# Six weight pieces instead of four on the first token tile of two projections

### What is the reference?

```
for i in range(2):                      # second block
    h = rms_norm(x, norm_pre[i])
    if i == 0:                          # gmlp_mixer
        proj = h @ w_in                 # 1024 x 6144, phase "gin"
        ... layer norm, spatial product, gates ...
        y = gated @ w_out               # 2048 x 1024, phase "gout"
    else:                               # dilated_attention_mixer
        proj = h @ w_in                 # 1024 x 10240, phase "din"
        ... rope, three dilated windows, gate ...
        y = gated @ w_out               # 1024 x 1024, phase "dout"
    x = x + rms_norm(y, norm_post[i])
```

### Which lines change?

The first two pieces of `gin` and of `din` get places for their split weights outside the ring (columns 4096 to 8191 of `work`). On tile 0 PE now takes six pieces (four of chunk 0, two of chunk 1), then the same six on tile 1. Tile 1's turning on PE stands before the fifth piece instead of before the fourth. On DVE the order in the tail becomes: split of piece 0, rows of tile 0, splits of pieces 1 and 2, the second tile's output, split of piece 3, `normalise` of tile 1, split of piece 4, rows of tile 1; before, all three first splits stood ahead of tile 0's rows. ACT splits piece 4 ahead of tile 1's rows.

```diff
+EXTRA_BLOCKS = {("gin", 0, 0): (4096, 5120, 6144, 7168), ("din", 0, 0): (4096, 5120, 6144, 7168)}
+EXTRA = {(ph, c, pair + i): at[2 * i:2 * i + 2] for (ph, c, pair), at in EXTRA_BLOCKS.items() for i in range(2)}
+RING = [p for p in SPLITS if p not in EXTRA]
+RING_AT = {p: n for n, p in enumerate(RING)}
+WIDE = {"gin": 6, "din": 6}
+SECOND_TURNED = {"gin": ("gin", 1, 0), "din": ("din", 1, 0)}
...
+        def w_slot(p):
+            if p in EXTRA:
+                return tuple(work_r[:, at:at + 2 * NC].rearrange("p (k n) -> p k n", k=2) for at in EXTRA[p])
+            s = RING_AT[p] % SPLIT
+            return w_hi[:, s, :, :], w_lo[:, s, :, :]
...
+                    if ph in WIDE and c == 0:                      # PE, project
+                        for tt in tts:
+                            for p in pieces_of(ph)[:WIDE[ph]]:
+                                if p == SECOND_TURNED[ph] and tt == tts[0]:
+                                    norm_turns(ph, 1)
+                                if tt == tts[0]:
+                                    weights(p)
+                                for k in range(2):
+                                    product(ph, p[1], p, k, tt)
...
-                    if i >= SPLIT:                                 # ACT, split_until
-                        act.wait_ge(*used_last(SPLITS[i - SPLIT]))
+                    if p in RING_AT and RING_AT[p] >= SPLIT:
+                        act.wait_ge(*used_last(RING[RING_AT[p] - SPLIT]))
...
-                split_until(first + SPLIT)                         # ACT, end_of
+                split_until(first + SPLIT + (len(tts) == 2))
...
                 if len(tts) == 2:                                  # DVE, end_of
                     normalise(following, 0)
+                    split_until(first + 1)
+                    norm_tile(following, 0)
                 if len(tts) == 4:
                     norm_tile(following, 0)
                 split_until(first + SPLIT - 1)
-                if len(tts) == 2:
-                    norm_tile(following, 0)
                 process_tile(ph, 1, tts[-1])
                 split_until(first + SPLIT)
                 if len(tts) == 2:
                     normalise(following, 1)
+                    split_until(first + SPLIT + 1)
                 for tt in tiles_of(following)[1:]:
                     norm_tile(following, tt)
```

More of the change, by code:

```diff
@@ L283, in first_then_second_block @@
         h_lo = sb("h_lo", [P, 4096], F32R)
+        with nc.sbuf_tensor("work_r", [P, WORK_W], F32R) as work_r:
+            pass
         work = sb("work", [P, WORK_W])
@@ L760, in product @@
                 kt = p[2] * 2 + k
-                s = SPLIT_AT[p] % SPLIT
+                high, low = w_slot(p)
                 if kt == 0:
@@ L772, in product @@
                 at = k_tile(ph, c, kt)
-                pe.matmul(bank, hT(h_hi, ph, at, tt), w_lo[:, s, k, lo:lo + w], start=first, stop=False)
-                pe.matmul(bank, hT(h_lo, ph, at, tt), w_hi[:, s, k, lo:lo + w], start=False, stop=False)
-                mm = pe.matmul(bank, hT(h_hi, ph, at, tt), w_hi[:, s, k, lo:lo + w], start=False, stop=last)
+                pe.matmul(bank, hT(h_hi, ph, at, tt), low[:, k, lo:lo + w], start=first, stop=False)
+                pe.matmul(bank, hT(h_lo, ph, at, tt), high[:, k, lo:lo + w], start=False, stop=False)
+                mm = pe.matmul(bank, hT(h_hi, ph, at, tt), high[:, k, lo:lo + w], start=False, stop=last)
                 if last:
@@ L803, in project @@
                         continue
+                    if ph in WIDE and c == 0:
[7 more added lines that the diff above has]
+                                    product(ph, p[1], p, k, tt)
+                        if between:
+                            between(c)
+                        continue
                     if c == 0 and pairs <= SPLIT:
@@ L820, in project @@
                         if p in ending:
+                            continue
+                        if ph in WIDE and p in pieces_of(ph)[:WIDE[ph]]:
+                            if after_piece:
+                                after_piece((p, 0))
+                                after_piece((p, 1))
                             continue
@@ L1125, in split_until @@
                     act.wait_ge(*landed[PIECE_AT[p] % RAW].seen(p))
-                    if i >= SPLIT:
-                        act.wait_ge(*used_last(SPLITS[i - SPLIT]))
-                    act.activation(w_hi[:, i % SPLIT, :, :], raw[:, PIECE_AT[p] % RAW, :, :], ACT.Copy) \
+                    if p in RING_AT and RING_AT[p] >= SPLIT:
+                        act.wait_ge(*used_last(RING[RING_AT[p] - SPLIT]))
+                    act.activation(w_slot(p)[0], raw[:, PIECE_AT[p] % RAW, :, :], ACT.Copy) \
                         .then_inc(*weights_hi.at(p))
@@ L1162, in end_of @@
                 following, tts = FOLLOWING[ph], tiles_of(ph)
+                first = SPLIT_AT[(following, 0, 0)]
                 for tt in tts[:-1]:
@@ L1165, in end_of @@
                     squares_of(tt)
-                first = SPLIT_AT[(following, 0, 0)]
                 if len(tts) == 4:
@@ L1736, in split_until @@
                     dve.wait_ge(*weights_hi.seen(p))
-                    dve.tensor_tensor(w_lo[:, i % SPLIT, :, :], raw[:, PIECE_AT[p] % RAW, :, :],
-                                      w_hi[:, i % SPLIT, :, :].bitcast(F32), ALU.subtract).then_inc(*weights_lo.at(p))
+                    high, low = w_slot(p)
+                    dve.tensor_tensor(low, raw[:, PIECE_AT[p] % RAW, :, :], high.bitcast(F32), ALU.subtract).then_inc(*weights_lo.at(p))
                 at[0] = max(at[0], n)
```

### What did one profiled run look like?

One profiled execution on the slowest core, in us unless ns is written; L12 is line 12 of the kernel. 1 busy time (PEld: TensorE's weight loads), 2 busy tenths in 40 slices (PEclk: granted clock), 3 DMA queues, 4 the chain that ended last, 5 costly groups with the idle time before them and its releaser, 6 DMA issues.

```text
span 1192.6 us, 16740 instructions
## 1 busy us (share of the span) xinstructions
PE 1114.8 (93%) x5877; PEld 892.2 (75%) x5877; DVE 724.9 (61%) x1320; ACT 600.0 (50%) x1176; POOL 262.1 (22%) x324
## 2 busy tenths in 40 slices
PE   5989999998989989999897999999799999999997
PEld 1667677777778777787686887888688887888886
DVE  3487877777764665743456586664655646455543
ACT  3345554444862456645654644453554455544552
POOL 2582521182006151221202031000122202021101
PEclk8999999999999999999999999999899999999999
DMA  8856453425013232232206756556366664444301
GB/s 330 171 177 198 127 157 111 136 88 156 21 56 111 71 119 76 74 92 67 70 2 204 247 155 196 156 176 195 112 206 176 193 182 128 133 124 124 124 1 53
DMA packets 79289, 157.92 MB, mean 132 GB/s; under 512 B 5792, under 2 KB 6088, under 8 KB 78952
## 3 DMA queue, kind: packets, MB, share of 16 engines
q1 hardware_dynamic: 75880, 147.41, 40.0%
q0 software_dynamic: 3328, 9.46, 3.4%
HBM read 153.73 MB, written 3.11 MB: 132 GB/s over the span
## 4 chain that ended last, share of the span: by engine, by line
PE 77%; DVE 10%; ACT 5%; issue 3%; POOL 3%; DMA 2%; SPq 0%; DVEq 0%; POOLq 0%; ACTq 0%
PE bank L773 18%; PE bank L775 18%; PE bank L774 18%; PE bank L922 5%; PE bank L897 4%; PE bank L907 3%; PE bank L999 3%; DVE w_lo L1737 2%; PE bank L972 2%; PE bank L984 2%; POOL small L1539 2%; PE bank L793 2%; DVE work L1757 2%; ACT w_hi L1128 1%; DMA work<-in_w_ada_dram 1%
## 5 line engine op out<-in xcount | busy, mean ns | idle before, releaser
L773 PE MATMUL bank<-w_lo,h_hi 128*128 128x512 f32 (+1 forms) x1152 | 458.0, 398 | 26.7 <-DVE h_lo L1806 10.0
L775 PE MATMUL bank<-w_hi,h_hi 128*128 128x512 f32 (+1 forms) x1152 | 443.6, 385 | 0.0
L774 PE MATMUL bank<-w_hi,h_lo 128*128 128x512 f32 (+1 forms) x1152 | 443.3, 385 | 0.0
L1737 DVE TENSOR_TENSOR w_lo<-raw,w_hi 128x1024 fp32r<-128x1024 f32 x224 | 286.5, 1285 | 169.3 <-ACT w_hi L1128 168.1
L1128 ACT ACTIVATE w_hi<-raw 128x1024 fp32r<-128x1024 f32 x224 | 235.9, 1058 | 268.5 <-PE bank L775 228.2
L773 PEld LDWEIGHTS bank<-w_lo,h_hi 128*128 128x128 f32 x1152 | 219.8, 191 | 76.0 <-issue 27.9
L775 PEld LDWEIGHTS bank<-w_hi,h_hi 128*128 128x128 f32 x1152 | 219.2, 190 | 44.2
L774 PEld LDWEIGHTS bank<-w_hi,h_lo 128*128 128x128 f32 x1152 | 220.1, 191 | 38.5
L922 PE MATMUL bank<-work,stage 128*128 128x128 f32 x640 | 90.3, 281 | 0.0
L1725 POOL TENSOR_TENSOR stage<-stage 128x512 f32<-128x512 f32 x24 | 42.4, 1786 | 217.8 <-DVE stage L551 217.8
L922 PEld LDWEIGHTS bank<-work,stage 128*128 128x128 f32 x640 | 81.6, 197 | 0.9 <-issue 0.4
(11 more groups left out here) (177 smaller groups left out, 1113.9 us busy)
## 6 DMA issues: line engine op xcount, KB each, us to landing
raw<-in_b_w_in_dram SPq DMA_DIRECT2D x80, 512.0 KB, 3.7
raw<-in_w_in_dram SPq DMA_DIRECT2D x56, 512.0 KB, 3.9
raw<-in_a_w_in_dram SPq DMA_DIRECT2D x48, 512.0 KB, 4.3
raw<-in_w_ada_dram SPq DMA_DIRECT2D x32, 512.0 KB, 3.7
work<-in_w_ada_dram SPq DMA_DIRECT2D x16, 512.0 KB, 11.4
raw<-in_w_out_dram SPq DMA_DIRECT2D x16, 512.0 KB, 3.5
raw<-in_a_w_out_dram SPq DMA_DIRECT2D x16, 512.0 KB, 3.5
raw<-in_b_w_out_dram SPq DMA_DIRECT2D x8, 512.0 KB, 3.5
```

Of the source, the lines that this page charges most:

```text
L773: pe.matmul(bank, hT(h_hi, ph, at, tt), w_lo[:, s, k, lo:lo + w], start=first, stop=False)
L774: pe.matmul(bank, hT(h_lo, ph, at, tt), w_hi[:, s, k, lo:lo + w], start=False, stop=False)
L775: mm = pe.matmul(bank, hT(h_hi, ph, at, tt), w_hi[:, s, k, lo:lo + w], start=False, stop=last)
L1737: dve.tensor_tensor(w_lo[:, i % SPLIT, :, :], raw[:, PIECE_AT[p] % RAW, :, :], w_hi[:, i % SPLIT, :, :].bitcast(F32), ALU.subtract).then_i ...
```

### How long did it take before?

| | before |
|---|---|
| median of 3 runs | 1196.97 us (1193.67 to 1198.55) |
| profiled execution | 1194.44 us, its span 1192.6 us |
| PE busy | 1114.8 us (93%) |
| DVE busy | 724.9 us (61%) |
| ACT busy | 600.0 us (50%) |
| L773, all PE waits on DVE's h_lo (L1806) | 10.0 us |
| DVE split of one piece (L1737), mean | 1285 ns, 224 times |
| ACT split of one piece (L1128), mean | 1058 ns, 224 times |
| PE in the chain that ended last | 77% |

### Faster or slower?

The edit cost 0.83% of the run time.

| | before | after |
|---|---|---|
| median | 1196.30 us (4 runs, 1193.67 to 1198.55) | 1206.42 us (4 runs, 1203.47 to 1207.95) |
| profiled execution, its span | 1194.44 us, 1192.6 us | 1205.54 us, 1203.7 us |
| ratio, 95% interval | | 1.0083, 1.0064 to 1.0102 |

The account below looks back on a forecast made before the run. The prediction took PE to be bound by what feeds it at both starts. To the kernel before it added 0 us for the gating and 2 us for the dilated projection: likeliest 1199 us, range 1192 to 1203.

Parts of the forecast that it names:

- PE starts tile 0 about 2.2 us sooner: Both starts: moving two of three splits behind tile 0's rows starts PE about 2.2 us sooner, without bringing later work forward.
- PE stands for the fourth piece and about 3 us for the sixth: Both starts: PE waits for DVE's split of piece 3, then about 3 us for piece 5, split behind tile 1's rows.
- piece 5's split about 1.9 us behind the point at which PE went on before: Each start: piece 5's split comes about 1.9 us after the point where PE previously continued; one term of the lateness sum.
- the 1.2 us of the sum: Each start: tile 1's rows come about 1.2 us later, with piece 4 split ahead of them and PE turning tile 1 later.
- the one piece already done (1.4 us): Each start: credit of 1.4 us taken off the lateness, for one piece PE has already done.
- 1 to 2 us: Each start: predicted net lateness to the end of six pieces on both tiles, 1 to 2 us.
- The 0 us added for the gating start: Gating start: lateness of 1 to 2 us set against about 1.6 us of half clock possibly not recurring; 0 us added.
- the 1.6 us of half clock after the 1.98 us stand: Gating start: about 1.6 us lost at half clock after tile 1's stand in the kernel before, regained if it does not recur.
- The 2 us added for the dilated start: Dilated start: 2 us added, from lateness of 1 to 2 us; a new 3 us stand might also bring half clock.
- The upper end of 1203 us: Whole kernel: slow end of the predicted range 1192 to 1203 us; slower by over 0.5% had chance 0.08.

### Why was the prediction wrong?

The forecast was 1199 us, 2 us above the kernel before, with 1203 as its upper end. The kernel took 1206.42 us against 1196.30, 10.1 us more. The main cause is the sixth piece: ACT and DVE split it behind tile 1's rows, while PE asks for it on tile 0, one piece after tile 1 is turned. PE then stands idle for it, 3.17 us at the gating start and 2.65 us at the dilated one. With this one split moved ahead of tile 1's rows on both engines, and nothing else, the kernel took 1195.60 us (1196.98 for the kernel before beside it), and the whole loss of 10.1 us was gone. The forecast saw this stand coming; what failed is its price.

Below, a stand is time in which PE is idle before a piece, half clock is a granted clock of 0.50, and the lag is how much later a product starts than the same one in the trace of the kernel before.

- That PE starts tile 0 about 2.2 us sooner, and that this is not the end of the chain: right. The first stand fell from 3.43 to 1.17 us at the gating start, at the dilated start the lag fell from 3.85 to 1.70 us, and the new order alone, with four pieces as before, took 1197.67 us against 1196.98: nothing gained, since the second tile's output, squares and normalise come no sooner.
- That PE stands for the fourth piece and about 3 us for the sixth: right in the places and, for the sixth, in the length. The reading that PE came for the fourth piece in the kernel before right when its split ended (851.8 us) was off: PE still had the turning of tile 1 to do and took that piece at 853.76 us. In the changed kernel it stood 2.56 and 3.49 us for it. With five pieces on the first tile instead of six that stand stayed (3.5 us at the dilated start) and the kernel took 1198.02 us, so by itself it cost little.
- The term "piece 5's split about 1.9 us behind the point at which PE went on before" (piece 5 is the sixth, counted from 0): at the gating start this came out, 2.0 us (658.95 less the lag of 2.97, against 654.02). At the dilated start it was 4.7 us (865.11 less 3.85, against 856.58). PE came out of the fourth piece's stand at half clock (0.50 from 855 to 860 us), turned tile 1 in 1.91 us instead of 1.03, and tile 1's rows were ready 2.6 us later instead of the 1.2 us of the sum. These 4.7 us less the one piece already done (1.4 us), and about 1.6 us more for the slow matmuls behind the sixth piece's stand (an estimate: eight of them, each some 0.2 us longer than at full clock), make the 4.9 us by which the lag grew over the six pieces (3.85 to 8.77). The forecast had 1 to 2 us.
- The 0 us added for the gating start: this term of the sum was mis-sized. It rested on the 1.6 us of half clock after the 1.98 us stand not coming again. It came again: after the stand of 3.17 us the window from 660 to 665 us had a granted clock of 0.66. The change at the gating start alone took 1199.66 us, a ratio of 1.0027 (1.0009 to 1.0044) to the kernel before, or 3.2 us.
- The 2 us added for the dilated start: this is the larger miss. The change there alone took 1204.56 us, a ratio of 1.0068 (1.0053 to 1.0084), or 8.1 us. Two things were missing from the 2 us. The first is half clock after the stands, which the text held possible but left out of the sum. With 14 and 11 spare matmuls put into the two stands, so that PE worked where it had stood, the clock stayed at 1.00 from 850 to 870 us, the lag grew by 1.3 us over the six pieces, within the forecast, and the kernel took 1203.83 us, 2.6 us less (the intervals of the two overlap). The second was never thought of. Six pieces hold all six places until tile 1 has had them, two in the extra block and four in the ring. ACT, and behind it DVE, cannot split the seventh until the third, the first of the ring, has had its last product on tile 1, as ACT's waits from 855 to 880 us in the changed kernel show (in all, times, longest):

```profile
ACT w_hi L1163 <- PE bank L793: 9.5, 3, 8.9
```

  DVE, idle 8.64 us for that split, comes to the finished chunk's rotations late. PE later waits 1.4 us for a bank that they hold and 0.5 us for a turning. Over the four pieces behind the block the lag grew by 2.4 us (8.77 to 11.17); with five pieces it grew by 1.2 us, with four by none. No run frees the places and leaves the rest as it is: that this 2.4 us comes from them is read from the traces.
- The upper end of 1203 us was too near for a chain of four stands in which each can bring half clock.

Why the split could go first at no cost stood in the traces too. In the changed kernel DVE was idle, for 0.45 us at one start and 2.14 us at the other, before tile 1's gains, since PE turned the tile late. One more split of 1.2 us fits there for the most part, and it takes away a stand of 3 us.

The Trainium skill, in "TensorE: Matmul & The Clock Gate", section "What's actually happening", says that the clock's ratio is set by "how busy the PE has been recently". The traces agree: with the same weights at nearly the same times, filled stands had 1.00 where empty ones had 0.50.

What stays open: what half clock costs at the dilated start, since it does not come alike each time. With the same six pieces and no spare matmuls the lag grew there by 4.9 us in one trace and by 2.5 us in another, against 1.3 us at full clock; the part behind the block was 2.4 to 2.5 us in all three. With the sixth split moved ahead, the dilated start still ended 1.8 us later than in the trace of the kernel before and the gating start 3.2 us sooner, so how the regained time divides between the two starts is open too.

### What carries over to other kernels?

When a consumer is made to take more items before it changes block, look at where the producers' written order has the last of them: an item asked for early and made behind the next block's rows turns the gain into a longer wait. Here the one place in that order was worth 10.8 us (1206.42 us against 1195.60), the reordering around it nothing (1197.67 us against 1196.98). Count also how long the longer block holds its buffers, since the producers stop until the first is free, and price a stand on TensorE with the half clock behind it, not with its idle time alone.

### What did the runs show of the hardware?

Which stand of PE is followed by half clock (a granted clock of 0.50) did not go by its length alone. In the kernel before, one of 1.98 us was (0.50 from 654 to 657 us), one of 1.19 us at the dilated start was not (1.00). In the changed kernel one of 2.56 us at the gating start was not (1.00 from 650 to 660 us), one of 2.65 us at the dilated start was (0.66 from 865 to 870 us). With the change at the dilated start alone the stand for the sixth piece was longer, and the clock stayed at 1.00 from 865 to 870 us:

```profile
865.91 0.47 PE L791 MATMUL bank<-w_lo,h_hi 128*128 128x512 f32 x1 [3.28 <-DVE w_lo L1773]
```

One place, in code that no edit touches, had either outcome: behind the stand of the first line (kernel before) the clock was 1.00, behind that of the second (change at the gating start alone) 0.52 for the next 3.2 us, which cost about 1.5 us.

```profile
719.91 0.47 PE L773 MATMUL bank<-w_lo,h_hi 128*128 128x512 f32 x1 [2.48 <-ACT w_hi L1128]
...
726.79 0.64 PE L791 MATMUL bank<-w_lo,h_hi 128*128 128x512 f32 x1 [2.49 <-ACT w_hi L1163]
```

The same instructions at the gating start of the changed kernel cost 0.6 us against the kernel before in one trace, 1.6 and 3.3 us in two others.
